# A second attention with scores from rounded parts, transposed shared values and a DMA swap

## What was changed

The score product of each head becomes three matmuls of rounded parts, with the two heads alternating. For this, queries and keys of both attentions are kept as a high part (ScalarE) and a low part (VectorE), in room freed elsewhere. The shared values `vb` are made like the other projections, with the weights stationary and 512 tokens moving; ScalarE copies them out, TensorE transposes four tiles, and ScalarE scales them. The rotation's swap of halves is done by four DMAs of 32 partitions each, issued from ScalarE's queue. Some small VectorE operations wait on another semaphore than before.

```diff
@@ tensor engine, projections
-            s = S_PROJ2 + 4
-            await_slab(s)
-            b = take("vb")
+            whole("vb", S_PROJ2 + 4)
+            whole("kb", S_PROJ2 + 5)
+            wait_emptied(pe, "vb")
+            b = take("vb_turned")
             for i in range(TT):
-                for k in range(KD):
-                    w = tile(s, k)
-                    last = three(psum[:, b, P * i:P * i + P], h_hi[:, k, P * i:P * i + P], h_lo[:, k, P * i:P * i + P],
-                                 *w, k == 0, k == KD - 1)
-            last.then_inc(w_used, 1)
-
-            def rope_turn(name, src, n):
-
-                pe.wait_ge(turn_landed, 16)
-                pe.wait_ge(roped, n)
-                b = take(name)
-                pe.matmul(psum[:, b, :], turn_m[:, :], src, start=True, stop=True).then_inc(filled[b], 1)
-
-            whole("kb", S_PROJ2 + 5)
+                last = pe.transpose(psum[:, b, P * i:P * i + P], vb_cols[:, P * i:P * i + P], ident[:, :])
+            last.then_inc(filled[b], 1)
             for c in range(4):
                 whole(("qb", c), S_QB + c)
-                if c == 0:
-                    rope_turn("kb_turn", kb[:, :], 1)
-                else:
-                    rope_turn(("qb_turn", c - 1), qb[:, c - 1, :], 1 + 2 * c)
@@ tensor engine, units
                     if i == 0:
                         if windowed:
-                            pe.wait_ge(roped, 4 + 2 * c)
+                            pe.wait_ge(turned_ready, 2 + c)
                         else:
-                            wait_emptied(pe, ("slab", S_MIX2 + 2 * c))
-                            wait_emptied(pe, ("slab", S_MIX2 + 2 * c + 1))
+                            pe.wait_ge(near_ready, 2 * c + 2)
                     for j in range(2):
                         take(("s2", t, j))
-                    for j in range(2):
-                        b = bank_of(("s2", t, j))
-                        r = DH * j
-                        if windowed:
-                            q_, k_ = qb[r:r + DH, c, P * i:P * i + P], kb[r:r + DH, P * kts[0]:P * kts[-1] + P]
-                        else:
-                            q_ = qa[r:r + DH, c, P * i:P * i + P]
-                            k_ = in_chunks(ka[r:r + DH, c, :].rearrange("p (r q) -> p r q", r=ROWS)
-                                           [:, :, KEY0[i]:KEY0[i] + 2 * COLS])
-                        pe.matmul(psum[:, b, 0:width2(t)], q_, k_, start=True, stop=True).then_inc(filled[b], 1)
+                    (q_hi, q_lo), (k_hi, k_lo) = ((qb_hi, qb_lo), (kb_hi, kb_lo)) if windowed else ((qa_hi, qa_lo), (ka_hi, ka_lo))
+                    for n, (q_, k_) in enumerate(((q_hi, k_hi), (q_hi, k_lo), (q_lo, k_hi))):
+                        for j in range(2):
+                            b = bank_of(("s2", t, j))
+                            r = DH * j
+                            if windowed:
+                                keys = k_[r:r + DH, P * kts[0]:P * kts[-1] + P]
+                            else:
+                                keys = in_chunks(k_[r:r + DH, c, :].rearrange("p (r q) -> p r q", r=ROWS)
+                                                 [:, :, KEY0[i]:KEY0[i] + 2 * COLS])
+                            last = pe.matmul(psum[:, b, 0:width2(t)], q_[r:r + DH, c, P * i:P * i + P], keys,
+                                             start=n == 0, stop=n == 2)
+                            if n == 2:
+                                last.then_inc(filled[b], 1)
...
-                if t == 3:
-                    rope_turn(("qb_turn", 3), qb[:, 3, :], 9)
@@ scalar engine
             b = wait_filled(act, "vb")
-            for i in range(TT):
-                last = act.activation(vb[:, i, :], psum[:, b, P * i:P * i + P], ACT.Identity, scale=rcol[:, 4 + i:5 + i])
-            last.then_inc(emptied[b], 1)
-            for s in range(S_QB, S_QB + 5):
-                split_high(s)
+            act.activation(vb_cols[:, :], psum[:, b, :], ACT.Copy).then_inc(emptied[b], 1)
+
+            def swap_halves(n):
+
+                act.wait_ge(roped, 1 + 2 * n)
+                src = qb[:, n - 1, :] if n else kb[:, :]
+                for r in range(0, P, DH // 2):
+                    to = r + DH // 2 if r % DH == 0 else r - DH // 2
+                    act.dma_start(swapped[to:to + DH // 2, :], src[r:r + DH // 2, :]).then_inc(swap_landed, 16)
+
+            def keep_vb():
+
+                b = wait_filled(act, "vb_turned")
+                for i in range(TT):
+                    last = act.activation(vb[:, i, :], psum[:, b, P * i:P * i + P], ACT.Identity, scale=rcol[:, 4 + i:5 + i])
+                last.then_inc(emptied[b], 1)
+
+            def turned_to_high(n):
+                act.wait_ge(roped, 2 + 2 * n)
+                act.activation(qb_hi[:, n - 1, :] if n else kb_hi[:, :], z_t, ACT.Identity).then_inc(turned_high, 1)
+
+            split_high(S_QB)
+            swap_halves(0)
+            split_high(S_QB + 1)
+            keep_vb()
+            for c in range(4):
+                if c:
+                    split_high(S_QB + c + 1)
+                turned_to_high(c)
+                swap_halves(c + 1)
 
             for t in range(UN2 + 3):
+                if t >= 2 and t % 2 == 0 and t // 2 <= 8:
+                    j = t // 2 - 1
+                    wait_emptied(act, ("slab", S_MIX2 + j))
+                    act.activation((qa_hi, ka_hi)[j % 2][:, j // 2, :], z_m, ACT.Identity).then_inc(near_high, 1)
...
+                if t == 4:
+                    turned_to_high(4)
@@ vector engine
-            def embed(name, dst):
-
-                b = wait_filled(dve, name)
-                dve.tensor_tensor(z_t, psum[:, b, :], sin_sb[:, :], ALU.mult).then_inc(emptied[b], 1)
+            def embed(n, dst):
+
+                dve.wait_ge(swap_landed, 16 * 4 * (n + 1))
+                dve.tensor_tensor(z_t, swapped[:, :], sin_sb[:, :], ALU.mult).then_inc(dve_step, 1)
+                steps.n += 1
                 done(dve.tensor_tensor(z_c, dst, cos_sb[:, :], ALU.mult))
-                wait_emptied(dve, name)
-                dve.tensor_tensor(dst, z_t, z_c, ALU.add).then_inc(roped, 1)
+                dve.tensor_tensor(z_t, z_t, z_c, ALU.add).then_inc(roped, 1)
+
+            def turned_low(n):
+
+                dve.wait_ge(turned_high, n + 1)
+                low_, high_ = (qb_lo[:, n - 1, :], qb_hi[:, n - 1, :]) if n else (kb_lo[:, :], kb_hi[:, :])
+                dve.tensor_tensor(low_, z_t, high_.bitcast(F32), ALU.subtract).then_inc(turned_ready, 1)
+                dve.wait_ge(turned_ready, n + 1)
...
             for c in range(4):
                 split_low(S_QB + c + 1)
-                if c == 0:
-                    embed("kb_turn", kb[:, :])
-                else:
-                    embed(("qb_turn", c - 1), qb[:, c - 1, :])
+                embed(c, qb[:, c - 1, :] if c else kb[:, :])
                 b = wait_filled(dve, ("qb", c))
                 dve.scalar_tensor_tensor(out=qb[:, c, :], in0=psum[:, b, :], scalar=-float(DH) ** -0.5, in1=rs[:, :],
                                          op0=ALU.mult, op1=ALU.mult).then_inc(roped, 1)
                 dve.wait_ge(roped, 3 + 2 * c)
+                turned_low(c)
...
-                    if j < 8 and j % 2 == 0:
-                        dve.tensor_tensor(in_blocks(qa[:, j // 2, :]), in_rows(psum[:, b, :]), in_rows(rs_q), ALU.mult)                           .then_inc(emptied[b], 1)
+                    if j < 8:
+                        if j:
+                            dve.wait_ge(near_ready, j)
+                        if j % 2 == 0:
+                            dve.tensor_tensor(in_blocks(z_m), in_rows(psum[:, b, :]), in_rows(rs_q), ALU.mult).then_inc(emptied[b], 1)
+                        else:
+                            dve.tensor_tensor(z_m, psum[:, b, :], rs[:, :], ALU.mult).then_inc(emptied[b], 1)
...
+                if t >= 2 and t % 2 == 0 and t // 2 <= 8:
+                    j = t // 2 - 1
+                    dve.wait_ge(near_high, j + 1)
+                    dve.tensor_tensor((qa_lo, ka_lo)[j % 2][:, j // 2, :], z_m, (qa_hi, ka_hi)[j % 2][:, j // 2, :].bitcast(F32),
+                                      ALU.subtract).then_inc(near_ready, 1)
                 if t == 4:
-                    embed(("qb_turn", 3), qb[:, 3, :])
+                    embed(4, qb[:, 3, :])
+                if t == 5:
+                    turned_low(4)
```

More of the change, by code:

```diff
@@ L87, in constants @@
     f = p % DH
-    turn = np.zeros((P, P), np.float32)
-    turn[p, np.where(f < DH // 2, p + DH // 2, p - DH // 2)] = 1.0
-    out["k_turn"] = turn
     out["k_dist"] = np.abs(p[:, None] - np.arange(2 * T - P)[None, :] + T - P).astype(np.float32)
@@ L173, in program @@
         ident = place("ident", [P, P])
-        turn_m = place("turn_m", [P, P])
         rows = place("rows", [P, P])
@@ L248, in program @@
         count_sb = count_0[:, :], rs_fin[:, :]
```

(76 more changed lines are left out.)

## The program it belongs to

```python
u = rms_norm(h, mix_norm[l])
z = u @ w_in[l]
qa, ka, va, qb, kb, vb, ga, gb = jnp.split(z, SPLITS, axis=-1)
ya = neighbourhood_attention_2d(qa, ka, va, na_rpb[l])   # 8 heads of 64; 8 rows x 16 columns of keys on an 8 x 64 grid
qb = rope(qb.reshape(B, T, NB_HEADS, HEAD_DIM), pos)     # 8 query heads
kb = rope(kb.reshape(B, T, NB_KV_HEADS, HEAD_DIM), pos)  # 2 key heads, shared by 4 query heads each
vb = vb.reshape(B, T, NB_KV_HEADS, HEAD_DIM)
yb = windowed_gqa_sink(qb, kb, vb, sink_logit[l])        # |i - j| <= 128, softmax with a sink

# rope, for the two halves x1, x2 of a head
out = concatenate([x1 * cos - x2 * sin, x2 * cos + x1 * sin])

# scores in both attentions
s = einsum(q, k) * dh ** -0.5
```

## The kernel as it stood

| | |
|---|---|
| median of 3 runs | 1678.75 us (1675.83 to 1683.13) |
| span of the profiled execution | 1672.7 us |
| TensorE matmul busy | 1644.9 us (98%) |
| VectorE busy | 1109.2 us (66%) |
| ScalarE busy | 774.6 us (46%) |
| mean granted TensorE clock | 0.997 |
| landing of a 512 KB load of `w_in` (50 issues) | 3.7 us |

### Its profile

One profiled execution on the slowest core, in us unless ns is written; L12 is line 12 of the kernel. 1 busy time (PEld: TensorE's weight loads), 2 busy tenths in 40 slices (PEclk: granted clock), 3 DMA queues, 4 the chain that ended last, 5 costly groups with the idle time before them and its releaser, 6 DMA issues.

```text
span 1672.7 us, 26096 instructions
## 1 busy us (share of the span) xinstructions
PE 1644.9 (98%) x10241; PEld 1430.5 (86%) x10241; DVE 1109.2 (66%) x1666; ACT 774.6 (46%) x1292; POOL 191.9 (11%) x193
## 2 busy tenths in 40 slices
PE   7999999999999999999999999999999999999998
PEld 5777687888989989989899887777887899998997
DVE  4888766456757677767768526765455777586773
ACT  3565644223525575525345423554543554253553
POOL 0110210011022011010110231011000200101102
PEclk9999999999999999999999999999999999999999
DMA  9733137356388578464764155222236865537721
GB/s 333 240 131 127 38 99 225 106 159 168 97 218 209 146 164 196 135 143 124 209 159 115 38 145 110 64 60 65 76 100 184 211 159 142 150 80 199 178 87 51
DMA packets 287645, 235.79 MB, mean 141 GB/s; under 512 B 16523, under 2 KB 272455, under 8 KB 287511
## 3 DMA queue, kind: packets, MB, share of 16 engines
q1 hardware_dynamic: 250416, 185.10, 35.3%
q0 software_dynamic: 36752, 48.95, 16.4%
q10 hardware_dynamic: 360, 0.13, 0.0%
HBM read 226.28 MB, written 6.36 MB: 139 GB/s over the span
## 4 chain that ended last, share of the span: by engine, by line
PE 56%; DVE 2%; ACT 1%; DMA 1%; issue 1%; DVEq 0%; ACTq 0%
PE psum L730 10%; PE psum L731 10%; PE psum L732 10%; PE psum L1079 8%; PE psum L1082 8%; PE psum L1081 8%; PE psum L1229 1%; PE psum L1194 1%; PE psum L1249 1%; DMA w_raw<-in_w_out 1%; ACT ring_hi L1682 0%; DVE ring_lo L2271 0%; DVE w_lo L2031 0%; DVE part_raw L2279 0%; PE psum L1167 0%
## 5 line engine op out<-in xcount | busy, mean ns | idle before, releaser
L2271 DVE TENSOR_TENSOR ring_lo<-part_raw,ring_hi 128x1024 fp32r<-128x1024 f32 (+1 forms) x291 | 349.0, 1200 | 166.2 <-ACT ring_hi L1682 165.2
L1682 ACT ACTIVATE ring_hi<-part_raw 128x1024 fp32r<-128x1024 f32 (+1 forms) x291 | 300.5, 1038 | 312.4 <-PE psum L732 211.7
L1079 PE MATMUL psum<-h_hi,ring_hi 128*128 128x256 f32 x928 | 262.9, 283 | 1.8 <-ACT sq L1803 1.8
L1082 PE MATMUL psum<-h_hi,ring_lo 128*128 128x256 f32 x928 | 262.6, 283 | 0.0
L1081 PE MATMUL psum<-h_lo,ring_hi 128*128 128x256 f32 x928 | 262.6, 283 | 0.0
L730 PE MATMUL psum<-hid_hi,ring_hi 128*128 128x512 f32 (+1 forms) x536 | 207.3, 387 | 0.5 <-DVE x_res L2546 0.5
L731 PE MATMUL psum<-hid_lo,ring_hi 128*128 128x512 f32 (+1 forms) x536 | 206.9, 386 | 0.0
L732 PE MATMUL psum<-hid_hi,ring_lo 128*128 128x512 f32 (+1 forms) x536 | 206.8, 386 | 0.0
L1079 PE MATMUL psum<-n_hi,ring_hi 128*128 128x256 f32 x696 | 197.6, 284 | 3.1 <-DVE n_lo L2514 2.4
L1081 PE MATMUL psum<-n_lo,ring_hi 128*128 128x256 f32 x696 | 196.9, 283 | 0.0
L1082 PE MATMUL psum<-n_hi,ring_lo 128*128 128x256 f32 x696 | 196.9, 283 | 0.0
(11 more groups left out here) (332 smaller groups left out, 2828.4 us busy)
## 6 DMA issues: line engine op xcount, KB each, us to landing
part_raw<-in_ffn_w_up SPq DMA_DIRECT2D x66, 512.0 KB, 4.9
part_raw<-in_w_gate_up SPq DMA_DIRECT2D x51, 512.0 KB, 5.4
w_raw<-in_w_in SPq DMA_DIRECT2D x50, 512.0 KB, 3.7
part_raw<-in_ffn_w_gate SPq DMA_DIRECT2D x44, 512.0 KB, 6.3
part_raw<-in_ffn_w_down SPq DMA_DIRECT2D x32, 512.0 KB, 4.9
part_raw<-in_ffn_w_gate POOLq DMA_DIRECT2D x22, 512.0 KB, 7.6
part_raw<-in_ffn_w_up POOLq DMA_DIRECT2D x22, 512.0 KB, 9.8
sq<-in_w_ada SPq DMA_DIRECT2D x20, 512.0 KB, 4.8
```

The lines of the kernel that those rows point to most:

```text
L1079: pe.matmul(o, a_hi, b_hi, start=fresh, stop=False, skip_group_check=True)
L1082: last = pe.matmul(o, a_lo, b_hi, start=False, stop=True, skip_group_check=True)
L1682: act.activation(ring_hi[slot][:, 0:n], pool_raw[s_][b][:, 0:n], ACT.Identity).then_inc(f_high, 1)
L2271: dve.tensor_tensor(ring_lo[slot][:, 0:n], raw_[:, 0:n], ring_hi[slot][:, 0:n].bitcast(F32), ALU.subtract).then_inc(f_ready, 1)
```

## A guess before measuring

TensorE was taken to bound the kernel; 4.7 us from shared values, 4.4 from turns and 2 to 5 from scores made about 13, less 2 for waits, leaving 11 to 12: 1,667 us, range 1,661 to 1,675.

## Timing with the edit

The kernel needs nearly the same time, 0.47% more.

The kernel after took 1687.76 us (median of 8 runs, 1682.34 to 1691.40) against 1677.73 us for the kernel before (8 runs, 1673.54 to 1683.13), a ratio of 1.0047, 95% interval 1.0028 to 1.0065. The forecast was 1,667 us. The profiled execution took 1690.33 us with a span of 1688.5 us.

A forecast was written before the change was run, and what follows sets the result against it.

The forecast's parts named there:

- the 4.4 us of turns: Five matmul swaps of halves leave TensorE's queue, each 0.87 us more than a product: 4.4 us saved.
- That TensorE bounds the stretch and that work taken from it leaves the time: TensorE, busy 98% of the span: what leaves its queue leaves the time if other engines keep feeding it.
- The shared values: Their product on TensorE: 96 short matmuls, 10.7 us, become 24 long ones, 5.45, plus 0.5 for transposes; 4.7 us saved.
- The scores: Six products replace each unit's scores on TensorE, floor 0.67 us a unit; 24 narrow and 8 wide units save 2 to 5 us.
- The roundings of queries and keys: Off TensorE: 13 roundings of about 0.6 us on ScalarE and 13 subtractions of 0.7 us on VectorE.
- The swap, 3 us in a round of 5.7 us with some 2 us of slack: Swap by DMA between scaling slabs: estimated 3 us, round 5.7 us against 5.45 of products, some 2 us slack in the splits.
- The slack: Some 2 us of slack in the splits, to absorb rounds of 5.7 us against 5.45 us of products.
- The swap queued behind other transfers: Swaps queued with loads land after 9.9 us: round 12.6 us, four rounds lose about 28 us, time about 1,694 us.
- slower by over 0.5%: Outcome for the whole kernel: slower than before by over 0.5%, chance 0.06.
- the band of 0.5%: Outcome for the whole kernel: time within 0.5% of before, chance 0.20; faster by over 0.5% had 0.74.

## Afterwards

### Why the prediction was wrong

The main cause of the measured outcome is the swap of halves by DMA. Put alone into the kernel before, it made that kernel 0.87% slower (1692.74 against 1680.46 us). Taken alone out of the kernel after, with the matmul back, it left a kernel 0.41% faster than before (1670.22 against 1680.46 us), close to the 1,667 us that was forecast for the whole change.

In the stretch from the first product of the shared values to the first of the output projection, the kernel before takes 280.7 us, the kernel after 289.9, and the kernel after with the matmul swap 274.8. So the swap by DMA costs 15.1 us net: about 19.5 us of loss, less the 4.4 us of turns (the matmul swaps) that it saved. It does so in two ways.

- **A swap that meets the gather: 11.6 of the 15.1 us.** The gather of the near attention's values, eight transfers of 224 KB issued by GpSimd between 1020.8 and 1025.1 us, lies in the kernel before too, where nobody waits for it before step 21 of the unit loop. The four DMAs of the fourth swap, issued between its last transfers, landed after 9.7 to 13.9 us, where the median was 2.1. VectorE stood 10.8 us before the rotation, and behind it in its queue was the softmax of the first units, so that TensorE stood 12.5 us and then found its clock down. With the gather put behind the last swap, no swap took over 2.2 us and the stretch fell from 289.9 to 278.3 us, of which 0.7 us had been lost before the gather began, while the same move in the kernel before changed nothing (280.7 us both). The Trainium skill, "DMA: Bandwidth & Descriptors", section "Issuing engines are not separate DMA queues", says that transfers started by different engines run on the same DMA engines and interleave. The trace agrees: from 1022 to 1038 us the DMA engines were busy throughout (share 1.09, then 1.06), and transfers of the two queues landed in turn, a gather transfer issued at 1022.45 us at 1032.1, the swap DMA issued at 1022.77 at 1032.5, the next gather transfer at 1033.9 and the next swap DMA at 1035.5. Whether the gather's bytes held the swap or the way its completions are ordered, no run here separates.
- **The issues on ScalarE's queue: the other 3.5 us net.** ScalarE issues four DMAs a swap, 0.61 us each, and the rounding of the next weight slab stands behind them in the same queue. So a round, from one rotated tile to the next, took 7.49 us against 5.45 us of products, and with the gather out of the way TensorE still waited for the slab three times, 4.7 us in all. With two issues instead of four on that queue the round was 6.2 us and the stretch 273.8 us; with eight it was 10.1 us and the stretch 292.0. The same section of the Trainium skill calls the time that an engine needs to start a DMA "usually small relative to the DMA itself"; here one issue took 0.61 us against a landing of 2.0, and four in a row 2.44, and the measurement decides.

Step by step:

- That TensorE bounds the stretch and that work taken from it leaves the time: right as a premise, as the version with the matmul swap shows. With the swap by DMA the other engines no longer kept up.
- The shared values, forecast to go from 10.7 us to 5.45 us, with 0.5 for the transposes: right, 5.44 us and about 0.4.
- The scores, forecast to save 2 to 5 us: right, at the lower end. A narrow unit went from 0.73 to 0.66 us, the forecast's floor; a wide one from 0.95 to 0.82 us, where 1.05 had been assumed for before. That is 24 x 0.07 + 8 x 0.13 = 2.7 us.
- The roundings of queries and keys, taken to cost TensorE next to nothing: right. With all of them and the matmul swap, TensorE waited 1.8 us for them and for the softmax, and values and scores, 4.8 + 2.7 = 7.5 us by their spacings, gave 5.85 us.
- **The swap, 3 us in a round of 5.7 us with some 2 us of slack: the step that failed, in both of its terms.** The 3 us for the transfer came from the usual landing of a weight load, 3.7 us. In four of the five swaps they were too many, where a DMA landed in 1.9 to 2.8 us; in the fourth it took up to 13.9 us, and that is the 11.6 us. The issue of the DMAs was put at nothing and the slab's rounding taken as running beside it; the issues take 2.44 us of ScalarE's in-order queue ahead of that rounding, so that the round is 7.5 us, and that is the 3.5 us. The slack was about as forecast: three rounds of 6.2 us, together 2.3 us longer than their products, made TensorE wait for the slab only 0.3 us.
- **The swap queued behind other transfers: named as the way to slower, with the gather's 9.9 us as the landing in all four rounds and about 1,694 us as the time, and slower by over 0.5% given 0.06.** It came in one round of the four, with 13.9 us. The mechanism was seen and its chance set far too low. That the measured 0.47% slower lies just within the band of 0.5%, which had 0.20, is luck: the sum behind that band knew nothing of this loss. The kernel before shows the gather issued from 1020.0 to 1024.3 us, where the swaps would be, and shows what it does to a load issued beside it. The usual 3.7 us of the weight loads hides this one, which took 13.5 us and for which nobody waited:

```profile
L1358 SPq DMA_DIRECT2D w_raw<-in_w_in x1: 367/367/367, 1025.8 to 1025.8; - x1
...
DMA to landing us min/median/max: 13.5/13.5/13.5
```

Of the 15.8 us between the two profiled spans, 9.25 lie in the stretch, 1.2 ahead of it, and 5.2 in the output projection behind it, which took 51.2 us from first to last product instead of 46.0, waiting for a weight load of that projection. That wait isn't tied to the change by any run: the same projection took 53.3 us in the profiled run of the kernel after with the gather moved behind the last swap, 46.5 us with the DMA swap put alone into the kernel before and 46.6 us with the matmul swap in the kernel after. Why a load lands late there stays open.

### What to carry to other kernels

A DMA that replaces a short matmul has to be priced by three numbers, its issue time on the queue that issues it, what stands behind it in that queue, and its landing beside every other transfer of that moment; here these were 4 x 0.61 us, the weight rounding of the next slab, and 2 us or 13.9. A transfer in the background is free only as long as nobody in the foreground waits for another DMA: when a change makes a new DMA wait, list what else is issued in the same microseconds and move it if it can move (11.6 us here). Read the longest landing of that moment and not the median of the whole kernel. A swap by DMA with half of its issues on an idle queue and the gather moved was as good here as the matmul (0.43% and 0.41% faster than before), so what failed was the placing of the DMAs, and it won nothing over the matmul beyond noise. And a bundle of changes with one bad part looks like a bad bundle, so the parts should be timed apart: this one is 0.41% faster than before with its third part, the swap by DMA, taken out.

### What the runs showed of the hardware

- Score products of the two heads, which lie in different halves of the partitions and are issued in turn, overlap. Pairs of products of 64 x 384 start 0.18 to 0.27 us apart. At the pace of the single products of 128 x 512, which start 0.23 us apart, two products of 384 columns one after the other would take 0.34 us, by estimate. For pairs of 256 columns the whole unit, 0.66 us, is only what that pace gives (0.68):

```profile
1088.41 0.44 PE L1220 MATMUL psum<-kb_hi,qb_hi 64*128 64x384 f32 x2
1088.68 0.34 PE L1220 MATMUL psum<-kb_lo,qb_hi 64*128 64x384 f32 x2
1088.86 0.34 PE L1220 MATMUL psum<-kb_hi,qb_lo 64*128 64x384 f32 x2
```

- A wait of 2.5 us was followed by a stretch at the lower clock: after it, from 1013.8 us, products of 512 columns start 0.43 us apart instead of 0.23, which is 1.2 instead of 2.4 GHz (granted clock 0.66 over 1013 to 1018 us). Over the end of the 12.5 us wait and the work behind it, 1038 to 1050 us, the granted clock was 0.50. These two waits cost more than their length. Not every wait did: in the kernel after with the gather moved, the waits of at most 1.8 us left the granted clock at 1.00 from 1000 to 1060 us.
- A large gather delays what is issued beside it, from whichever engine: 64 KB copies from ScalarE's queue took 9.7 to 13.9 us instead of 2.0, and a 512 KB load from SyncE's queue 13.4 us in the kernel after and 13.5 in the kernel before instead of 3.7.
- The issue of a 64 KB DMA between partitions keeps ScalarE's queue for 0.51 to 0.61 us, mostly; two of the issues, one in the kernel after and one with eight issues a swap, took 1.3 and 1.4 us, and no run shows why.
